# FFN row sums in the down projection: ScalarE negatives and accumulating transfers in place of GpSimd subtractions, another product order in the last chunk, and one more row block whose bias is added by transfers

## The chip, the cores and the metric

The kernel runs on one core of one Trainium2 chip. The metric is the device time of one execution in microseconds. The core's engines are TensorE (PE: matmuls; PEld: weight loads), VectorE (DVE), ScalarE (ACT), GpSimd (POOL) and SyncE (SP). Each has its own instruction queue and works through it in order. Transfers (DMA) are issued from SP's queue (q1 in the profile) and from POOL's queue (q0); accumulating transfers, which add what they read to their destination, are issued from POOL's.

## What is computed

One decoder layer on 512 positions of 2048 features, in float32. After a mixer (a short convolution group and an mLSTM group, concatenated and projected) and a first layer norm comes the part that matters here:

```python
def conv_ffn(x, w_up, w_ffn_conv, b_ffn_conv, w_down):
    hid = jnp.einsum('bsd,df->bsf', x, w_up)
    hid = causal_dwconv(hid, w_ffn_conv, b_ffn_conv)
    val, gate = hid[..., :D_FF], hid[..., D_FF:]
    return jnp.einsum('bsf,fd->bsd', jax.nn.silu(gate) * val, w_down)
...
        ff = conv_ffn(x, w_up[l], w_ffn_conv[l], b_ffn_conv[l], w_down[l])
        x = layer_norm(alpha * x + ff, ln2_g[l], ln2_b[l])
```

D_FF is 5632. The change touches the last product (the down projection by w_down) and the last layer norm.

## The kernel before

**Stages.** The program runs the mixer's input projections, the mLSTM chunks, the output projection, the first norm, the up projection with its convolution and gate (up to about 1720 us), then the down projection (about 1720 to 2148 us) and the last norm (to 2172 us). All large products split each float32 operand into a high and a low part and do three matmuls (`mm3`, lines 1779 to 1783).

**The down projection.** Its product is done by a Strassen-like scheme: each operand is cut into 2x2 blocks and seven products P1 to P7 stand for eight. The hidden rows were stored in DRAM (`h_dram`) by the up stage, and the contraction of 44 hidden tiles is cut into six chunks of 4, 4, 4, 4, 3, 3 pairs (`CHUNK_PAIRS`). In each chunk the seven products are done one after the other in the order P1 P2 P6 P5 P7 P3 P4 (`ORDER`); I call one product of one chunk a phase (index i), number the phases through as k = 7c + i, and call one pair of a phase a round (index s over all 154 rounds, `DOWN`). A round is 12 matmuls of 512 columns.

**Operands of a phase.** The weights come in four blocks (`da11`, `da12`, `da21`, `da22`, loaded by SP; some are summed by accumulating transfers of POOL, `down_s1` and `down_s3`, others by DVE, `down_s2` and `down_s4`). The hidden rows come in four blocks (`hb11`, `hb12`, `hb21`, `hb22`, `load_hidden` on SP) and four sums of them: t1 = hb12 - hb11 (for P5), t2 = hb22 - t1 (for P6), t3 = hb22 - hb12 (for P7), t4 = hb21 - t2 (for P4). In chunk 0 DVE does t1 and t2 (lines 1753 and 1758); all others are `tensor_tensor` subtractions on POOL (`down_t1` to `down_t4`, lines 702 to 725). t1 and t4 use the buffer `hy`, t2 overwrites `hb11`, t3 overwrites `hb12`.

**How a round is fed.** ACT walks the rounds: at a phase's first round `hid_split` writes the high part of the next phase's rows (line 1101), and at round s `down_split(s + 4)` writes the high part of a weight slot (line 1084); there are five slots, so ACT does this when PE starts round s. DVE walks the same rounds: `hid_lo_part` (lines 1663, 1666) and `down_lo_part` (line 1655) write the low parts, `add_out` (line 1698) adds the finished phase from PSUM into `acc`, and `out_stats` (line 1702) takes the norm's statistics in the last chunk. In chunk 0 the first touch of each quarter of `acc` is an ACT copy (line 1127). PE may start phase k when the adds of phase k - 2 are done (`down_product`: `pe.wait_ge(added, 2 * (k - 1))`).

**Queues.** POOL's order in chunk c is: t1, t2, the two `down_s3`, t3, t4, the two `down_s1` of the next chunk. Between chunks 0 and 2 POOL also issues four accumulating transfers of 1 MB each that add the residual to `acc` (`add_residual`, line 732); two of them, (1,1) and (1,0), stand at the end of chunk 0's list, and the second of these waits until the adds of phase 5 are done. SP's order for chunk c + 1 is: `hb11` (after t4 of chunk c), `da21`, `hb12`, `da11`, `hb22`, `da12`, `hb21`, `da22`.

**The end.** The norm's four row blocks are finished in the order `FIN` = 2, 3, 0, 1. For the first two (`BIAS_BY_DMA = 2`) the bias was written to `out` during the up stage (line 525); DVE multiplies by the gain (line 1718), ACT by the reciprocal deviation (line 1134), and POOL adds the rows onto `out` (line 761). For the last two DVE also adds the bias (line 1723) and SP stores the rows. `finish(0)` and `finish(1)` come on DVE after the last round's work and ahead of the adds of the last phase.

Of the kernel before, what the change touches and what calls it, by code (L numbers as in the profile page):

```python
# [25 lines left out]
NP = len(ORDER)  # L26
N_UP = NP * GROUPS
# [8 lines left out]
CHUNKS = len(CHUNK_PAIRS)  # L36
SLOT0 = [NP * sum(CHUNK_PAIRS[:c]) for c in range(CHUNKS + 1)]
# [17 lines left out]

FIN = [2, 3, 0, 1]
TAIL_PARTS = [(0, 1024), (1024, 2048)]
BIAS_BY_DMA = 2
# [72 lines left out]
def build(nc, x_t, x_rows, w_mix, w_out, w_up, w_down, b_gates, conv_w, gain, ln1_cols, ffn_conv,  # L131
          ln1_rows, ln2_rows, ident_in, head_rows_in, causal_in, out):
    ctx = ExitStack()
    with ctx:
# [131 lines left out]
        s2_out, s4_out = sem("s2_out"), sem("s4_out")  # L266
# [13 lines left out]
        s2_up, s4_up = sem("s2_up"), sem("s4_up")  # L280
# [12 lines left out]
        s2_down, s4_down = sem("s2_down"), sem("s4_down")  # L293
        t1_sum, t2_sum, t3_sum, t4_sum = sem("t1_sum"), sem("t2_sum"), sem("t3_sum"), sem("t4_sum")
        hc_lo = sem("hc_lo")
        down_hi, down_lo, down_done, half_done = sem("down_hi"), sem("down_lo"), sem("down_done"), sem("half_done")
# [58 lines left out]
        def down_target(k, u):  # L355
            th, fd = TARGET[ORDER[k % NP]]
            bank = (0 if k % 2 else 4) + 2 * u
            return (acc[:, 2 * th + u, 1024 * fd:1024 * fd + 1024], ps[:, bank:bank + 2, :].rearrange("p b n -> p (b n)"),
                    th, fd)

        def sums_after(s):
# [12 lines left out]
            return todo  # L374

# [33 lines left out]
        def _(sp):  # L409
# [48 lines left out]
            sp.wait_ge(s2_out, 4)  # L458
# [6 lines left out]
            sp.wait_ge(s4_out, 4)  # L465
# [98 lines left out]
            for c in range(CHUNKS - 1):  # L564
                sp.wait_ge(t4_sum, OUT_CHUNKS + c + 1)
                load_hidden(c + 1, 0, hb11)
                sp.wait_ge(down_lo, slot_no(c, 4, 0))
# [9 lines left out]
                sp.wait_ge(hc_lo, NP * c + 7)  # L577
                load_hidden(c + 1, 2, hb21)
# [18 lines left out]
        def _(pool):  # L597
# [23 lines left out]
            def out_s3(c, p):  # L621

                pool.wait_ge(s2_out, 4 * c + p + 2)
# [32 lines left out]
            def up_s3(m):  # L656

                pool.wait_ge(up_lo, NP * (m - 1) + 1)
                pool.wait_ge(s2_up, m)
# [3 lines left out]
            def up_s4(m):  # L663

                pool.wait_ge(up_lo, NP * (m - 1) + 2)
                pool.wait_ge(s2_up, m)
# [41 lines left out]
            def down_t2(c, g):  # L708
                pool.wait_ge(hb_in[3], 16 * (c + 1))
                pool.wait_ge(t1_sum, OUT_CHUNKS + c + 1)  # L710
                pool.wait_ge(hc_lo, NP * c + 1)
                pool.tensor_tensor(hb11[:, 0:g, :], hb22[:, 0:g, :], hy[:, 0:g, :], ALU.subtract).then_inc(t2_sum, 1)

            def down_t3(c, g):
                pool.wait_ge(hb_in[3], 16 * (c + 1))
                pool.wait_ge(t1_sum, OUT_CHUNKS + c + 1)
                if c == 0:
                    pool.wait_ge(down_lo, slot_no(0, 3, 0))
                pool.tensor_tensor(hb12[:, 0:g, :], hb22[:, 0:g, :], hb12[:, 0:g, :], ALU.subtract).then_inc(t3_sum, 1)

            def down_t4(c, g):
                pool.wait_ge(hb_in[2], 16 * (c + 1))
                pool.wait_ge(t2_sum, OUT_CHUNKS + c + 1)
                pool.wait_ge(hc_lo, NP * c + 4)
                pool.tensor_tensor(hy[:, 0:g, :], hb21[:, 0:g, :], hb11[:, 0:g, :], ALU.subtract).then_inc(t4_sum, 1)
# [39 lines left out]
        def _(act):  # L765
# [109 lines left out]
            def out_split(s):  # L875
# [16 lines left out]
                else:  # L892
                    act.wait_ge(s2_out if what == "P6" else s4_out, 4 * c + p + 1)
# [66 lines left out]
            def up_split(n):  # L960
# [11 lines left out]
                else:  # L972
                    act.wait_ge({"P6": s2_up, "P3": s4_up}[what], m if what == "P6" else 16 * m)
# [91 lines left out]
            def down_split(s):  # L1065

                c, i, p = DOWN[s]
                what = ORDER[i]
# [12 lines left out]
                else:  # L1081
                    act.wait_ge({"P6": s2_down, "P3": s4_down}[what], n + 1)
                src = (da11, da12, da21, da22, dx)[BLOCK[what]]
                act.activation(dslot_hi[s % DOWN_SLOTS][:, :], src[:, p, :], ACT.Copy).then_inc(down_hi, 1)

            def hid_split(c, i):

                what, g, k = ORDER[i], CHUNK_PAIRS[c], NP * c + i
# [7 lines left out]
                if what in ("P1", "P2", "P3"):  # L1096
                    act.wait_ge(hb_in[{"P1": 0, "P2": 2, "P3": 3}[what]], 16 * (c + 1))
                else:
                    act.wait_ge({"P6": t2_sum, "P5": t1_sum, "P7": t3_sum, "P4": t4_sum}[what], OUT_CHUNKS + c + 1)
# [13 lines left out]
            for s in range(N_DOWN):  # L1113
# [1082 lines left out]
```

## Time and profile before

| | us |
|---|---|
| median of 3 runs (lowest, highest) | 2170.28 (2167.21, 2173.6) |
| the profiled execution | 2173.76 |
| its span | 2171.9 |
| PE busy in the span | 2117.2 (97%) |
| DVE busy | 1592.0 (73%) |
| ACT busy | 949.6 (44%) |
| POOL busy | 265.7 (12%) |

The profiled execution is 3.5 us slower than the median of the runs, within their scatter. Busy shares are averages over stages with different limits, so what an edit is worth has to be read from its own stage: which engine PE waits for there, and what that engine waited for.

### The profile page before, as it was taken

Reading aid. Unit: us, or ns where it says so; the run is one execution under the profiler, and the core shown is the slowest. Engines: PE = TensorE matmul, PEld = TensorE weight load, DVE = VectorE, ACT = ScalarE, POOL = GpSimd, SP = SyncE. Lnnn points to the kernel's source line nnn. Section 1 sums busy time; section 2 is a strip of 40 time slices with the busy share of each in tenths; the row PEclk is TensorE's granted clock in tenths of the full one; section 3 lists DMA queues with packets and bytes.
Section 4 is the critical chain, followed back from the end, with each engine's and each line's share of the span. In section 5 each row is a group of like instructions: output and inputs, shape, how many; then the busy total and the mean of one; then the engine's idle time right before and its main releaser. Section 6 shows DMA issues by size and latency. Waiting matters only on the chain. (4 is left out here: it accounts for less than half of the span.)

```text
span 2171.9 us, 26843 instructions
## 1 busy us (share of the span) xinstructions
PE 2117.2 (97%) x10583; PEld 1793.4 (83%) x10583; DVE 1592.0 (73%) x1860; ACT 949.6 (44%) x1107; POOL 265.7 (12%) x241
## 2 busy tenths in 40 slices
PE   9999999999999998999999999999999999999995
PEld 7888888888888887788888888888888787888874
DVE  4354424423338997988888888888888788999998
ACT  4332222221123446555555555555555554444442
POOL 0000000000001304011111111111111023221220
PEclk9999999999999999999999999999999999999998
DMA  6222222242227626898888887887777887775463
GB/s 239 97 97 78 90 89 93 78 166 97 96 87 232 177 68 166 217 249 229 219 211 210 243 221 204 206 232 217 201 190 203 271 246 201 207 240 144 142 192 78
DMA packets 93754, 375.88 MB, mean 173 GB/s; under 512 B 8908, under 2 KB 21228, under 8 KB 80320
## 3 DMA queue, kind: packets, MB, share of 16 engines
q1 hardware_dynamic: 63328, 263.22, 34.3%
q0 software_dynamic: 30304, 110.99, 26.4%
q8 instruction: 82, 1.34, 0.2%
q14 instruction: 40, 0.33, 0.0%
HBM read 326.46 MB, written 26.21 MB: 162 GB/s over the span
## 5 line engine op out<-in xcount | busy, mean ns | idle before, releaser
L2062 PE MATMUL ps<-xb,slot_hi 128*128 128x512 f32 x2408 | 607.0, 394 | 11.7 <-DVE hid L1532 11.7
L2062 PEld LDWEIGHTS ps<-xb,slot_hi 128*128 128x128 f32 x2408 | 434.6, 190 | 91.9 <-issue 13.6
L2066 PEld LDWEIGHTS ps<-xb,slot_lo 128*128 128x128 f32 x2400 | 327.9, 191 | 23.6
L2066 PE MATMUL ps<-xb,slot_lo 128*128 128x256 f32 x2400 | 334.9, 282 | 0.0
L772 ACT ACTIVATE w_hi<-raw 128x2048 fp32r<-128x2048 f32 x56 | 107.4, 1918 | 424.4 <-PE ps L1783 421.9
L1154 DVE TENSOR_TENSOR w_lo<-raw,w_hi 128x2048 fp32r<-128x2048 f32 x55 | 125.9, 2289 | 213.7 <-ACT w_hi L772 213.7
L1781 PE MATMUL ps<-act_hi,w_hi 128*128 128x512 f32 x640 | 249.7, 390 | 0.0
L1783 PE MATMUL ps<-act_hi,w_lo 128*128 128x512 f32 x640 | 249.1, 389 | 0.0
L1782 PE MATMUL ps<-act_lo,w_hi 128*128 128x512 f32 x640 | 249.0, 389 | 0.0
L1501 DVE TENSOR_TENSOR slot_lo<-unit_odd,slot_hi 128x1024 fp32r<-128x1024 f32 x153 | 187.5, 1225 | 37.6 <-ACT slot_hi L974 37.4
L974 ACT ACTIVATE slot_hi<-unit_odd 128x1024 fp32r<-128x1024 f32 x154 | 163.1, 1060 | 108.6 <-PE ps L2066 75.6
L1501 DVE TENSOR_TENSOR slot_lo<-unit_even,slot_hi 128x1024 fp32r<-128x1024 f32 x147 | 179.6, 1222 | 36.9 <-ACT slot_hi L974 36.7
L974 ACT ACTIVATE slot_hi<-unit_even 128x1024 fp32r<-128x1024 f32 x147 | 155.8, 1060 | 94.4 <-PE ps L2066 76.5
L1781 PE MATMUL ps<-slot_hi,hc 128*128 128x512 f32 x372 | 145.7, 392 | 9.3 <-DVE acc L1698 5.4
L1532 DVE TENSOR_TENSOR hid<-hid,ps 128x256 f32<-128x256 f32 x301 | 126.2, 419 | 37.4 <-ACT hid L1008 30.4
L1783 PE MATMUL ps<-slot_hi,hc 128*128 128x512 f32 x372 | 144.8, 389 | 0.0
L1782 PE MATMUL ps<-slot_lo,hc 128*128 128x512 f32 x372 | 144.8, 389 | 0.0
L1008 ACT ACTIVATE hid<-ps 128x256 f32<-128x256 f32 x172 | 66.1, 384 | 175.6 <-PE ps L2066 175.3
L1781 PEld LDWEIGHTS ps<-act_hi,w_hi 128*128 128x128 f32 x640 | 120.1, 188 | 27.0 <-issue 2.3
L1783 PEld LDWEIGHTS ps<-act_hi,w_lo 128*128 128x128 f32 x640 | 120.1, 188 | 24.9
L1782 PEld LDWEIGHTS ps<-act_lo,w_hi 128*128 128x128 f32 x640 | 120.1, 188 | 24.7
L1542 DVE SCALAR_TENSOR_TENSOR yy<-hid,fc,yy 128x511 f32<-128x511 f32 (+1 forms) x172 | 128.6, 748 | 3.9 <-ACT yy L1020 0.9
(238 smaller groups left out, 3431.8 us busy)
## 6 DMA issues: line engine op xcount, KB each, us to landing
raw<-w_mix SPq DMA_DIRECT2D x56, 1024.0 KB, 4.9
unit_odd<-w_up SPq DMA_DIRECT2D x88, 512.0 KB, 6.5
unit_even<-w_up SPq DMA_DIRECT2D x84, 512.0 KB, 6.5
da<-w_down SPq DMA_DIRECT2D x16, 2048.0 KB, 12.6
unit_odd<-w_up POOLq DMA_DIRECT2D x44, 512.0 KB, 8.5
unit_even<-w_up POOLq DMA_DIRECT2D x42, 512.0 KB, 8.6
da<-w_down POOLq DMA_DIRECT2D x20, 1024.0 KB, 9.7
oa<-w_out SPq DMA_DIRECT2D x6, 2048.0 KB, 7.9
```

What stands on the lines that cost most here:

```text
L772: act.activation(w_hi[:, s % SPLIT, :], raw[:, s % RAW, :], ACT.Copy).then_inc(tile_hi, 1)
L974: act.activation(slot_hi[(n + 2) % 3][:, :], unit[m % 2][:, BLOCK[ORDER[i]], :], ACT.Copy).then_inc(up_hi, 1)
L1008: act.activation(hid[g % 2][:, t, 256 * half:256 * half + 256], ps[:, up_bank(m, i), 0:256], ACT.Copy).then_inc(hid_act, 1)
L1154: dve.tensor_tensor(w_lo[:, s % SPLIT, :], raw[:, s % RAW, :], w_hi[:, s % SPLIT, :].bitcast(F32), ALU.subtract).then_inc(tile_lo, 1)
L1501: dve.tensor_tensor(lo_slot(n)[:, :], unit[m % 2][:, BLOCK[ORDER[i]], :], slot_hi[(n + 2) % 3][:, :].bitcast(F32), ALU.subtract).then_inc( ...
L1532: dve.tensor_tensor(x, x, cross, ALU.add).then_inc(hid_dve, 1)
L1542: dve.scalar_tensor_tensor(yy[:, t, lag:SEQ], hid[g % 2][:, t, 0:SEQ - lag], fc[:, c + 2 - lag:c + 3 - lag], yy[:, t, lag:SEQ], ALU.mult, ...
L1781: pe.matmul(dst, a[0], b[0], start=first, stop=False, skip_group_check=onto)
L1782: pe.matmul(dst, a[0], b[1], start=False, stop=False, skip_group_check=onto)
L1783: return pe.matmul(dst, a[1], b[0], start=False, stop=last, skip_group_check=onto)
L2062: pe.matmul(bank, hi[:, P * j:P * j + P], xb[:, i, j, :, :].rearrange("p r t -> p (r t)"), start=fresh and j == 0, stop=False, skip_group_ ...
L2066: last = pe.matmul(bank[:, 256:512], lo[:, P * j:P * j + P], xb[:, i, j, 0, :], start=False, stop=j == 7, skip_group_check=not fresh)
```

## The change

1. **Row sums.** t1 of chunks 1 to 5, t2 of chunks 1 to 5, and t3 and t4 of all chunks leave POOL's arithmetic. ACT writes the negative of one operand (`negated`, called by `sum_starts` at the third round of phases 0, 2, 5 and 6), and POOL issues an accumulating transfer that adds the other operand from `h_dram` (`add_hidden`). At phase 6 ACT waits for the landed t1 of the next chunk before it negates it for t2.
2. **Queues.** On POOL t1 and t2 of chunk c + 1 stand at the end of chunk c's list, behind the residual transfers; t3 stands between the two `down_s3`. On SP the load of `hb21` moves ahead, next to `hb11`, since no sum reads it from SBUF any more.
3. **Last chunk.** Its products are done in the order P1 P5 P6 P3 P7 P2 P4. Rows 2 and 3 are then complete one phase earlier, and `out_var` and `finish` of them move to the third round of phase 5. The weight sum for P3 goes to `dx`, in earlier rounds.
4. **Bias.** `BIAS_BY_DMA` is 3: the third row block (row 0) gets its bias by a transfer to `out` in the up stage, ACT scales it and POOL adds it onto `out`.
5. Semaphores of weight sums are shared between stages (`s2_sum`, `s4_sum`); the same instructions count them.

```diff
+DOWN_ORDERS = [ORDER] * (CHUNKS - 1) + [("P1", "P5", "P6", "P3", "P7", "P2", "P4")]
-BIAS_BY_DMA = 2
+BIAS_BY_DMA = 3
...
+            if c == CHUNKS - 1:
+                return [("S4", c, a) for a in {(0, 2): [0], (1, 0): [1], (1, 1): [2]}.get((i, p), [])]
...
             for c in range(CHUNKS - 1):
-                sp.wait_ge(t4_sum, OUT_CHUNKS + c + 1)
+                sp.wait_ge(h_neg, negations(c, 4))
                 load_hidden(c + 1, 0, hb11)
+                load_hidden(c + 1, 2, hb21)
...
-                sp.wait_ge(hc_lo, NP * c + 7)
-                load_hidden(c + 1, 2, hb21)
...
-            def down_t1(c, g):
-                for b in range(2):
-                    pool.wait_ge(hb_in[b], 16 * (c + 1))
-                pool.wait_ge(hc_lo, NP * c)
-                pool.tensor_tensor(hy[:, 0:g, :], hb12[:, 0:g, :], hb11[:, 0:g, :], ALU.subtract).then_inc(t1_sum, 1)
...
+            def add_hidden(c, b, dst, done):
+                g = CHUNK_PAIRS[c]
+                t = 2 * sum(CHUNK_PAIRS[:c]) + (g if b >= 2 else 0)
+                pool.dma_start(dst[:, 0:g, :],
+                               h_dram[t:t + g, :, 256 * (b % 2):256 * (b % 2) + 256].rearrange("k p t -> p k t"),
+                               accum_op=ALU.add).then_inc(done, 16)
+            def down_t1(c):
+                pool.wait_ge(h_neg, negations(c, 1))
+                add_hidden(c, 1, hy, t124_in)
...
+            for i in range(2):
+                pool.wait_ge(h_out[i], 16 * (NF // 2))
             for c in range(CHUNKS):
                 g = CHUNK_PAIRS[c]
-                if c:
-                    down_t1(c, g)
-                    down_t2(c, g)
                 for p in range(0, g, 2):
                     down_s3(c, p)
-                down_t3(c, g)
+                    if p == 0:
+                        down_t3(c)
                 if c == 1:
                     add_residual(0, 1, NP)
-                down_t4(c, g)
+                down_t4(c)
                 if c == 0:
                     add_residual(0, 0, 2)
                 if c + 1 < CHUNKS:
...
                 if c == 0:
                     add_residual(1, 1, 5)
                     add_residual(1, 0, 6)
+                if c + 1 < CHUNKS:
+                    down_t1(c + 1)
+                    down_t2(c + 1)
...
+            def negated(dst, src, c):
+                g = CHUNK_PAIRS[c]
+                act.activation(dst[:, 0:g, :], src[:, 0:g, :], ACT.Copy, scale=-1.0).then_inc(h_neg, 1)
+            def sum_starts(c, i, p):
+                if p != 2:
+                    return
+                at_p5 = NP * c + DOWN_ORDERS[c].index("P5") + 1
+                if i == 0:
+                    if c == 0:
+                        act.wait_ge(t1_sum, OUT_CHUNKS + 1)
+                    act.wait_ge(hb_in[1], 16 * (c + 1))
+                    negated(hb12, hb12, c)
+                elif i == 2:
+                    if c:
+                        act.wait_ge(t124_in, sums_in(c, 2))
+                    else:
+                        act.wait_ge(t2_sum, OUT_CHUNKS + 1)
+                    act.wait_ge(hc_lo, at_p5)
+                    negated(hy, hb11, c)
+                elif i == 5 and c + 1 < CHUNKS:
+                    act.wait_ge(hb_in[0], 16 * (c + 2))
+                    act.wait_ge(hc_lo, NP * (c + 1))
+                    negated(hy, hb11, c + 1)
+                elif i == 6 and c + 1 < CHUNKS:
+                    act.wait_ge(t124_in, sums_in(c + 1, 1))
+                    act.wait_ge(hc_lo, NP * (c + 1) + 1)
+                    negated(hb11, hy, c + 1)
...
                 if s + DOWN_AHEAD < N_DOWN:
                     down_split(s + DOWN_AHEAD)
+                sum_starts(c, i, p)
...
+                if c == CHUNKS - 1 and i == 5 and p == 2:
+                    out_var(0, 8)
+                    out_var(1, 8)
+                    finish(0)
+                    finish(1)
...
-            out_var(0, 12)
-            out_var(1, 12)
-            finish(0)
-            finish(1)
             add_out(last_k, 0)
```

## Rows read from the trace of the kernel before

**Rows 1.** Page, part 1: busy us (share of the span) and instructions of an engine

```profile
PE 2117.2 (97%) x10583; PEld 1793.4 (83%) x10583; DVE 1592.0 (73%) x1860; ACT 949.6 (44%) x1107; POOL 265.7 (12%) x241
```

**Rows 2.** Timeline of PE, 1750 to 2149 us: start us, us, instruction [idle before <-releaser]

```profile
1809.39 0.47 PE L1781 MATMUL ps<-slot_hi,hc 128*128 128x512 f32 x1 [2.70 <-ACT acc L1127]
1822.29 0.47 PE L1781 MATMUL ps<-slot_hi,hc 128*128 128x512 f32 x1 [1.74 <-DVE acc L1698]
...
2037.77 0.47 PE L1781 MATMUL ps<-slot_hi,hc 128*128 128x512 f32 x1 [0.32 <-DVE acc L1698]
2087.23 0.47 PE L1781 MATMUL ps<-dslot_hi,hc 128*128 128x512 f32 x1 [0.23 <-DVE acc L1698]
2097.06 0.46 PE L1781 MATMUL ps<-slot_hi,hc 128*128 128x512 f32 x1 [1.42 <-DVE acc L1698]
2123.62 0.47 PE L1781 MATMUL ps<-slot_hi,hc 128*128 128x512 f32 x1 [1.72 <-DVE acc L1698]
...
2148.01 0.39 PE L1783 MATMUL ps<-dslot_hi,hc 128*128 128x512 f32 x1
```

**Rows 3.** Timeline of ACT, 1790 to 1807 us (end of chunk 0)

```profile
1790.41 1.07 ACT L1084 ACTIVATE slot_hi<-da 128x1024 fp32r<-128x1024 f32 x1 [1.65 <-PE ps L1783]
1793.13 1.06 ACT L1084 ACTIVATE slot_hi<-da 128x1024 fp32r<-128x1024 f32 x1 [1.65 <-PE ps L1783]
1804.46 1.06 ACT L1101 ACTIVATE hc<-hb 128x1024 fp32r<-128x1024 f32 x1 [10.28 <-DMA hb<-h_dram]
...
1806.38 1.01 ACT L1127 ACTIVATE acc<-ps 128x1024 f32<-128x1024 f32 x1
```

**Rows 4.** Timeline of POOL, 1793 us: the issue of residual transfer (1,0)

```profile
1793.16 1.20 POOL L732 DMA_DIRECT2D acc<-res_dram  x1 [10.68 <-DVE acc L1698]
```

**Rows 5.** Transfers issued at 1776.5, 1793.2, 1800.1, 1874.2, 853.1 us: KB, us from issue to landing

```profile
hb<-h_dram SPq DMA_DIRECT2D x1, 512.0 KB, 27.9
...
acc<-res_dram POOLq DMA_DIRECT2D x1, 1024.0 KB, 15.1
...
da<-w_down POOLq DMA_DIRECT2D x1, 1024.0 KB, 14.2
...
da<-w_down POOLq DMA_DIRECT2D x1, 1024.0 KB, 8.3
...
xb_slot<-x1b POOLq DMA_DIRECT2D x1, 1024.0 KB, 11.2
```

**Rows 6.** Windows of PE: stretch, us, busy (x), granted clock, DMA share, GB/s

```profile
863.00:867.00 4.00, 0.51 (x4) 0.94 1.00 254
867.00:870.00 3.00, 3.00 (x8) 0.51 1.06 276
...
999.00:1019.00 20.00, 20.00 (x115) 1.00 0.89 250
```

**Rows 7.** Transfers issued at 2077 us (two) and at 2153.5 us

```profile
ln_rows<-ln_rows SPq DMA_DIRECT2D x2, 1024.0 KB, 12.9
...
out<-acc POOLq DMA_DIRECT2D x1, 512.0 KB, 13.9
```

**Rows 8.** Timeline of DVE, 2087 to 2094 us: a slot's low part alone and beside t3

```profile
2087.01 1.21 DVE L1655 TENSOR_TENSOR slot_lo<-da,slot_hi 128x1024 fp32r<-128x1024 f32 x1
...
2090.15 3.36 DVE L1655 TENSOR_TENSOR slot_lo<-da,slot_hi 128x1024 fp32r<-128x1024 f32 x1
```

**Rows 9.** Timeline of DVE, 2133 us to its last instruction

```profile
2133.00 0.96 DVE L1663 SCALAR_TENSOR_TENSOR hc<-hy,hc 128x768 fp32r<-128x768 f32 x1 [1.33 <-ACT hc L1101]
...
2146.12 0.39 DVE L1707 BATCH_NORM_AGGREGATE mv<-bstat 128x2 f32<-128x24 f32 x2
...
2151.94 1.21 DVE L1698 TENSOR_TENSOR acc<-acc,ps 128x1024 f32<-128x1024 f32 x1
...
2156.66 1.28 DVE L1723 SCALAR_TENSOR_TENSOR acc<-acc,rstd,ln_rows 128x1024 f32<-128x1024 f32 x1
...
2167.61 1.28 DVE L1723 SCALAR_TENSOR_TENSOR acc<-acc,rstd,ln_rows 128x1024 f32<-128x1024 f32 x1
```

More of the change, by code:

```diff
@@ L374, in sums_after, with down_weights, negations, sums_in @@
             return todo
+        def down_weights(c, what):
+            if what == "P3":
+                return dx if c == CHUNKS - 1 else da12
+            return (da11, da12, da21, da22, dx)[BLOCK[what]]
+        def negations(c, t):
+            return 4 * c + {1: -1, 2: 0, 3: 1, 4: 2}[t]
+        def sums_in(c, t):
+            return 16 * (c + 1 if t == 3 else 3 * c + {1: -1, 2: 0, 4: 1}[t])
         def out_blocks(c):
@@ L892, in out_split @@
                 else:
-                    act.wait_ge(s2_out if what == "P6" else s4_out, 4 * c + p + 1)
+                    act.wait_ge(s2_sum if what == "P6" else s4_sum, 4 * c + p + 1)
                 act.activation(oslot_hi[s % OUT_SLOTS][:, :], out_weights(what)[:, p, :], ACT.Copy).then_inc(out_hi, 1)
@@ L972, in up_split @@
                 else:
-                    act.wait_ge({"P6": s2_up, "P3": s4_up}[what], m if what == "P6" else 16 * m)
+                    act.wait_ge({"P6": s2_sum, "P3": s4_up}[what], S2_UP + m if what == "P6" else 16 * m)
                 act.activation(slot_hi[(n + 2) % 3][:, :], unit[m % 2][:, BLOCK[ORDER[i]], :], ACT.Copy).then_inc(up_hi, 1)
@@ L1067, in down_split @@
                 c, i, p = DOWN[s]
-                what = ORDER[i]
+                what = DOWN_ORDERS[c][i]
                 if s < DOWN_SLOTS:
@@ L1097, in hid_split @@
                     act.wait_ge(hb_in[{"P1": 0, "P2": 2, "P3": 3}[what]], 16 * (c + 1))
+                elif c == 0 and what in ("P6", "P5"):
+                    act.wait_ge({"P6": t2_sum, "P5": t1_sum}[what], OUT_CHUNKS + 1)
                 else:
-                    act.wait_ge({"P6": t2_sum, "P5": t1_sum, "P7": t3_sum, "P4": t4_sum}[what], OUT_CHUNKS + c + 1)
+                    act.wait_ge(t3_in if what == "P7" else t124_in, sums_in(c, {"P6": 2, "P5": 1, "P7": 3, "P4": 4}[what]))
                 src = {"P1": hb11, "P2": hb21, "P6": hb11, "P5": hy, "P7": hb12, "P3": hb22, "P4": hy}[what]
@@ L1134, in scale_rows @@
                     act.activation(acc[:, c, a:b], acc[:, c, a:b], ACT.Copy, scale=rstd[:, c:c + 1]).then_inc(scaled, 1)
-            for f in range(BIAS_BY_DMA):
+            for f in range(2):
                 ln_sqrt(3 + f, FIN[f], FIN[f] + 1)
-            for f in range(BIAS_BY_DMA):
+            for f in range(2):
                 scale_rows(f)
-            for f in range(BIAS_BY_DMA, NS):
-                ln_sqrt(3 + f, FIN[f], FIN[f] + 1)
+            ln_sqrt(3 + 2, FIN[2], FIN[2] + 1)
+            scale_rows(2)
+            ln_sqrt(3 + 3, FIN[3], FIN[3] + 1)
         @block.vector
@@ L1675, in down_s2 @@
                 if c:
-                    dve.wait_ge(s4_down, sum(CHUNK_PAIRS[:c]))
+                    dve.wait_ge(s4_sum, S4_DOWN + sum(CHUNK_PAIRS[:c]))
                 else:
                     dve.wait_ge(up_done, N_UP - NP + 4)
-                dve.tensor_tensor(dx[:, p, :], da21[:, p, :], da11[:, p, :], ALU.add).then_inc(s2_down, 1)
+                dve.tensor_tensor(dx[:, p, :], da21[:, p, :], da11[:, p, :], ALU.add).then_inc(s2_sum, 1)
             def down_s4(c, p):
                 n = sum(CHUNK_PAIRS[:c]) + p
-                dve.wait_ge(s2_down, n + 1)
-                dve.wait_ge(down_lo, slot_no(c, 1, p) + 1)
-                dve.tensor_tensor(da12[:, p, :], da12[:, p, :], dx[:, p, :], ALU.add).then_inc(s4_down, 1)
+                dve.wait_ge(s2_sum, S2_DOWN + n + 1)
+                if c == CHUNKS - 1:
+                    if p == 0:
+                        dve.wait_ge(da_in[A12], 16 * (c + 1))
+                    dve.wait_ge(down_lo, slot_no(c, 2, p) + 1)
+                    dve.tensor_tensor(dx[:, p, :], da12[:, p, :], dx[:, p, :], ALU.add).then_inc(s4_sum, 1)
+                else:
+                    dve.wait_ge(down_lo, slot_no(c, 1, p) + 1)
+                    dve.tensor_tensor(da12[:, p, :], da12[:, p, :], dx[:, p, :], ALU.add).then_inc(s4_sum, 1)
             def add_out(k, u):
```

75 lines of the change are left out of this document (37 added, 38 removed).

## The prediction, made before the changed kernel was run

> **What bounds the kernel now.** I read the page's busy shares first: PE works 97% of the span, DVE 73% [rows 1]. The down projection is where the change acts, so next comes PE's timeline there: only six matmuls start after a visible wait, 2.70, 1.74, 0.32, 0.23, 1.42 and 1.72 us, 8.1 us in all [rows 2]. From 2123.62 us to the last matmul at 2148.01 lie nine rounds, so a round is 2.73 us, a phase of four rounds 10.9 and one of three 8.2 [rows 2]. Everything else in this stage is PE's own work, which the change does not touch. After PE ends DVE goes on alone to 2168.9 us, without a gap longer than a wait for a square root [rows 9]. So at most 8.1 us can be won under PE, and some of the 20 us behind it; nothing limits what can be lost.
>
> The six waits have two kinds of origin. The 2.70 us goes back along ACT's queue: ACT waited 10.28 us for the rows of P2 in chunk 1 and reached the first-touch copies behind it only at 1806.38 [rows 3]. Those rows are `hb21`, issued at 1776.5 and landed 27.9 us later [rows 5], at 1804.4. The other five are late adds of DVE. Beside t3 on POOL a low part took 3.36 us on DVE where 1.21 is usual [rows 8], just ahead of the 1.42 us wait; the 1.72 us wait stands behind P2's statistics and two weight sums in the last chunk.
>
> **Part 1, the removed subtractions and the earlier hb21.** The 3.36 us instruction becomes 1.21, and `hb21`, loaded in phase 2 where it was phase 5, ahead of the crowd, no longer holds ACT. Taken alone this would return the 2.70, the 1.74, the 0.32, the 0.23 and the 1.42.
>
> **Part 2, what takes their place at the change of chunks 0 and 1.** ACT now stops at round 2 of phase 6 until t1 of chunk 1 has landed. Behind that wait on ACT's queue stand the next weight slot (the one issued at 1793.13 [rows 3]), all later slots, P2's rows and the first-touch copies; DVE's low parts and then PE wait for those. POOL can issue t1 only behind the residual transfer that starts at 1793.16 [rows 4], which landed 15.1 us later [rows 5], at 1808.3. The transfer issued behind it at 1800.1 took 14.2 us where the same kind took 8.3 at a quiet time [rows 5]: it stood in line. It landed 6.0 us after the residual for 1 MB. t1 is half as large, 3.0 us by that; half of the 11.2 us of an accumulating transfer in rows of the same 1 KB is 5.6 [rows 5]. I take 3.7, since the 11.2 holds a start that is hidden here, and keep 0 to 6.5: t1 lands at T1 = 1812, ends 1808 and 1815.
>
> The Trainium skill, "DMA: Bandwidth & Descriptors", Queues, rings and completion order, says that each issuing queue has its own ring on every DMA engine, consumed in ring order, and that an engine alternates between rings. By that rule t1 waits for the residuals on POOL's ring but not for SP's loads, as the 14.2 against 8.3 us suggests; if transfers of one queue shared the engines instead, t1 would land near 1794.4 + 8.3 = 1802.7, and the sum would fall to that of the first rival or little above.
>
> From T1 the chain is: negative 1.07, the late slot 0.96 (two ACT steps took 1.92 [rows 3]), its low part 1.21, some 0.15 of signalling, together 3.4 us: PE gets round 3 of phase 7 at 1815.4. It had run out at 1809.39 - 2.70 - 2.73 = 1803.96 [rows 2], so it stands for 11.4 us. A stop in the up stage, with PE busy for 0.51 of 4.00 us, was followed by 3 us at a granted clock of 0.51, that is 1.2 in place of 2.4 GHz [rows 6]; I charge 1.7 us for that. Round 3 ends at 1819.8. P2's rows and both copies are done five ACT steps behind the slot, at 1818.9, in time. P2 then starts at 1819.8 and P6 10.9 later, at 1830.7. t2, issued at 1813.1, lands at 1821.4 if it takes 8.3, and the five DVE steps that P6 needs behind it end near 1828.5. P6 started at 1822.29 before [rows 2], so this place **costs 8.4 us** net of the 2.70 and 1.74 that it swallows. The ends of T1 give 4.4 to 11.4.
>
> **The other chunk changes.** In chunks 1 to 3 t1 is issued about 6.6 us into phase 5 with nothing of POOL ahead of it; ACT asks for it at 17.4. Up to 10.8 us of transfer are free, and the quiet price is at most 8.3 [rows 5]: nothing. Then t2 has from 18.5 to 32.7. Each negative costs ACT about 1.07 us; ACT waits 1.65 us of each round [rows 3], which hides it. On POOL the second `down_s3` stands behind t3's wait, and the first behind t2 and, in chunk 0, behind the last hidden stores; P7 wants both sums only in phase 4, some 30 us later, so they cost nothing. On SP `da21` stands behind `hb21`, at most the 8.3 us of a quiet 1 MB if that; its own wait lies in phase 4 and S2 wants it a phase later. At the change of chunks 4 and 5 phases are 8.2 us long. The third round of phase 5 begins at 2087.0 - 16.4 + 5.5 = 2076.1, slot and negative end at 2078.0. The norm's rows, issued at 2077, took 12.9 us [rows 7] and load the engines. For t1, now 384 KB, I bound the transfer by 4.2 (its share of the 11.2) and 12.9 and take 9, near the quiet 8.3: landed at 2087.0. The negative, P5's rows and DVE's five steps end 7.4 later, at 2094.4, ahead of P5's turn at 2095.2. t2 lands at 2087.9 + 8.3 = 2096.2, a microsecond behind ACT's demand, and P6 starts about 0.5 late. Five ACT or DVE steps are the whole cover here: at 12.9 for t1 P6 is 4.2 late.
>
> **Part 3, order of the last chunk.** P2's statistics leave phase 2, one weight sum leaves it too, so the 1.72 us wait goes. Of the 0.32 + 0.23 + 1.42 + 1.72 = 3.69 us [rows 2] 0.5 remain: **-3.2 us**, bounds -3.7 and +0.8. The two `finish` blocks, 5.8 us from 2146.12 to 2151.94 [rows 9], move ahead of the last adds, but DVE has no gap between 2133.00 and the end [rows 9] into which they could go: moving them wins nothing. The statistics moved into phase 4 fill its gap and run 0.95 us over.
>
> **Part 4, the third bias by transfers.** DVE drops two instructions of 1.28 us [rows 9], 2.56. ACT's two scalings lie beside DVE. The last of four accumulating transfers to `out` landed after 13.9 us [rows 7], standing behind its fellows; six must now drain, the last two issued some 8 us ahead of DVE's end, while the first four start 6 us earlier. I take them as just hidden; uncovered they cost up to 1.5. Part 4 with the 0.95 gives **-1.6 us**, bounds -2.6 and 0. The added 1 MB bias transfer in the up stage is free: PE was busy 20.00 of 20.00 us around the second one, issued at 1000.8, with the engines 0.89 busy [rows 6].
>
> **The sum.** 8.4 - 3.2 - 1.6 = +3.6 us. The profiled execution took 2173.76 with a span of 2171.9; it would become 2177.4 with a span of 2175.5. That execution lies 3.5 above the median of 2170.28, so for the median I add 3.6 to it: **2173.9**. About 0.3%, 6.5 us, can be told from no change here; this is less.
>
> **Rivals.** First, **the wait on t1 is covered**: the residual drains sooner, or t1 does not stand behind it, and lands by 1800.5, from where PE would still get its slot at 1803.96. For it: 8.3 us is all that 1 MB needs alone. Against it: POOL issues t1 no sooner than 1794, and the line ahead of it. Then the 4.4 us of the first two waits are won too: -4.4 - 3.2 - 1.6 = -9.2, 2161.1.
>
> Second, **sums in series**, ending slower: each sum transfer is as slow as the norm's rows beside it, 12.9 us. t2 of chunk 1 then lands at 1826 and P6 of that chunk starts 2.3 later still; the short chunks turn -3.2 into +0.8. 8.4 + 2.3 + 0.8 - 1.6 = +9.9, 2180.2. It decides from about 10 us per transfer in chunk 5. With the residual's 15.1 us for each, the longer chunks lose about 1 us apiece, chunk 1 another 2.2 and chunk 5 some 8.5: about 2194. For it: 512 KB of `hb21` took 27.9 us in a crowd. Against it: `hb21` leaves that crowd.
>
> Third, **the early half only**: T1 at 1808, 4.4 in place of 8.4: 2169.9. That is the lower end of the forecast's own range, 2168 to 2177.
>
> **Chances.** Forecast with the third case 0.60 (of it 0.50 within 0.3%, 0.10 above), covered wait 0.17, series 0.23. So faster by over 0.3%: 0.17; within: 0.50; slower: 0.33. The range runs from the covered wait to a little beyond the series at 12.9: 2161 to 2186, leaving out the 15.1 end and what lies below the first rival.
>
> **What the profile would show.** PE idle 11 us near 1804 to 1815, with ACT's negative of t2 (the one at phase 6) released by a transfer and the granted clock near 0.5 behind it; if that idle is under 3 us, the first rival holds. `add_hidden` at the end of chunk 0 landing 15 us or more after its issue. No DVE low part over 2 us in the stage. In chunk 5 one wait under 1 us at P6; 4 us there is the second rival. DVE's last instruction about 35.5 us behind the start of phase 5, against 37.1 before. The forecast is wrong if ACT is not held at phase 6, or if the transfers to `out` end more than 2 us behind SP's last store.

## The result, and the profile after

The changed kernel takes 2180.6 us (median of five runs, 2180.04 to 2183.86) where the kernel before takes 2170.28 (by now five runs, 2167.21 to 2173.6): 1.0048 times as long, with an interval of 1.0037 to 1.006. It is slower, by 10.3 us by the medians. The forecast was 2173.9. The time lies nearest to the second rival, sums in series, 2180.2.

The profiled execution took 2180.04 us, span 2178.3. Its page, parts 1 and 3 (busy engines; the transfers from POOL's queue, with packets, MB and share of 16 engines' time):

```profile
PE 2119.8 (97%) x10583; PEld 1796.4 (82%) x10583; DVE 1559.1 (72%) x1858; ACT 968.5 (44%) x1131; POOL 230.9 (11%) x243
...
q0 software_dynamic: 41184, 122.52, 29.4%
```

Beside [rows 1], DVE works 33 us less, ACT 19 us more and POOL 35 us less, as the change means it. PE's 2.6 us more is not more work: the same 10583 matmuls, some at a lower clock. POOL's queue moves 11.5 MB more (110.99 before).

PE's waits from the second chunk on, in its timeline (start us, us, instruction, [idle before <- releaser]), with its last matmul:

```profile
1811.03 0.80 PE L1847 MATMUL ps<-slot_hi,hc 128*128 128x512 f32 x1 [8.21 <-DVE slot_lo L1713]
...
2104.86 0.77 PE L1847 MATMUL ps<-slot_hi,hc 128*128 128x512 f32 x1 [5.43 <-DVE acc L1762]
...
2148.94 0.47 PE L1847 MATMUL ps<-slot_hi,hc 128*128 128x512 f32 x1 [0.68 <-issue]
...
2156.97 0.39 PE L1849 MATMUL ps<-dslot_hi,hc 128*128 128x512 f32 x1
```

Six waits of [rows 2] became three, but two of the three are long. ACT's timeline ahead of them (L1132 is the negative that is written for t2) and POOL's (L753 a residual, L728 the sum's transfer):

```profile
1807.71 1.06 ACT L1132 ACTIVATE hb<-hy 128x1024 f32<-128x1024 f32 x1 [17.40 <-DMA hy<-h_dram]
...
2097.53 0.85 ACT L1132 ACTIVATE hb<-hy 128x768 f32<-128x768 f32 x1 [7.88 <-DMA hy<-h_dram]
```
```profile
1791.65 1.18 POOL L753 DMA_DIRECT2D acc<-res_dram  x1 [10.34 <-DVE acc L1762]
1792.35 1.80 POOL L728 DMA_DIRECT2D hy<-h_dram  x1
...
2082.59 1.27 POOL L728 DMA_DIRECT2D hy<-h_dram  x1 [13.10 <-ACT hy L1132]
```

Both times ACT stands until t1 has landed. The first time the weight slot of PE's next round is behind it on ACT's queue. The second time it is the rows of P5, which stands second in the last chunk's new order and needs t1 itself: the 5.43 us wait is ahead of P5. The transfers of t1, at chunks 0 to 1, 3 to 4 and 4 to 5 (KB, us from issue to landing):

```profile
hy<-h_dram POOLq DMA_DIRECT2D x1, 512.0 KB, 15.3
...
hy<-h_dram POOLq DMA_DIRECT2D x1, 384.0 KB, 5.0
...
hy<-h_dram POOLq DMA_DIRECT2D x1, 384.0 KB, 14.9
```

The last two are equal in size and differ by 10 us. The windows tell why (us; busy engines; granted clock; DMA share; GB/s):

```profile
2020.00:2025.00 5.00, 5.00 (x24) 4.14 (x23) 3.78 (x4) 2.71 (x3) 1.27 (x1) 1.00 0.68 119
...
2083.00:2087.00 4.00, 4.00 (x19) 3.33 (x18) 4.00 (x5) 2.87 (x3) 0.87 (x1) 1.00 1.01 430
2087.00:2091.00 4.00, 4.00 (x19) 3.31 (x18) 4.00 (x5) 1.06 (x1) 0.00 (x0) 1.00 1.04 365
...
1811.00:1814.00 3.00, 2.98 (x7) 2.40 (x8) 3.00 (x3) 3.00 (x4) 0.54 (x1) 0.50 1.11 165
1814.00:1817.00 3.00, 3.00 (x10) 2.33 (x10) 2.65 (x3) 3.00 (x4) 0.45 (x1) 0.66 1.11 201
```

The quick one had the DMA engines at 0.68 of their time, the slow one at 1.01 and more: A22 (1.5 MB) and the norm's rows (2 x 1 MB) had been issued from SP at 2080.4 and 2080.8. The last two lines show the clock at 1.2 GHz (0.50) after the long stop, then rising. Behind the 5.43 us stop it is 0.50 and then 0.58, in two stretches of 2.5 us.

The end: DVE's last instruction starts 16.94 us behind the last matmul's start, 19.60 before [rows 9] (2167.61 - 2148.01).

```profile
2173.91 1.28 DVE L1787 SCALAR_TENSOR_TENSOR acc<-acc,rstd,ln_rows 128x1024 f32<-128x1024 f32 x1
```

### The profile page after: what moved, and what is told of

Read it like the earlier page. It is cut to its first block and busy times, and to the rows that moved or that the text cites. A ratio compares the mean times of both kernels' runs of the same rounds, so it can differ in the third digit from the quotient of the medians.

```text
span 2178.3 us, 26863 instructions
## 1 busy us (share of the span) xinstructions
PE 2119.8 (97%) x10583; PEld 1796.4 (82%) x10583; DVE 1559.1 (72%) x1858; ACT 968.5 (44%) x1131; POOL 230.9 (11%) x243
## 5 line engine op out<-in xcount | busy, mean ns | idle before, releaser
L2128 PE MATMUL ps<-xb,slot_hi 128*128 128x512 f32 x2408 | 605.2, 393 | 11.4 <-DVE hid L1590 11.3
L1559 DVE TENSOR_TENSOR slot_lo<-unit_even,slot_hi 128x1024 fp32r<-128x1024 f32 x147 | 179.7, 1222 | 37.5 <-ACT slot_hi L998 37.2
## 6 DMA issues: line engine op xcount, KB each, us to landing
da<-w_down SPq DMA_DIRECT2D x16, 2048.0 KB, 11.4
da<-w_down POOLq DMA_DIRECT2D x20, 1024.0 KB, 11.5
```

The lines of the kernel that those rows point to most:

```text
L1559: dve.tensor_tensor(lo_slot(n)[:, :], unit[m % 2][:, BLOCK[ORDER[i]], :], slot_hi[(n + 2) % 3][:, :].bitcast(F32), ALU.subtract).then_inc( ...
L2128: pe.matmul(bank, hi[:, P * j:P * j + P], xb[:, i, j, :, :].rearrange("p r t -> p (r t)"), start=fresh and j == 0, stop=False, skip_group_ ...
```

## The experiments

My first theory: the loss comes from ACT's in-order wait for a landed t1, at two places, the change of chunks 0 and 1 (t1 held by POOL's queue) and of 4 and 5 (t1 beside SP's loads). Rivals: the added transfers and ACT steps cost time wherever they stand; an accumulating transfer in rows of 1 KB is slow by itself; the new order or the third bias bring the loss. Each set of runs had its own runs of the kernel before, medians 2169.15 to 2169.51.

**1. The sums alone.** The kernel after with the last chunk's order and the third bias undone:

```diff
-DOWN_ORDERS = [ORDER] * (CHUNKS - 1) + [("P1", "P5", "P6", "P3", "P7", "P2", "P4")]
-BIAS_BY_DMA = 3
+DOWN_ORDERS = [ORDER] * CHUNKS
+BIAS_BY_DMA = 2
```

> The kernel after with the order of the last chunk and the third bias by transfers undone: only the sums by negatives and transfers, and the earlier load of P2's rows, are left. My theory (the sums cost about 5.6 us at the change of chunks 0 and 1 and 4.2 at that of 4 and 5, the tail gains 2.65 by itself, and the new order spares the 1.72 us wait): 9 to 11.5 us over before, 2179.5 to 2182, plus the waits of the old order: 2180 to 2184; in the trace the long waits near 1811 and 2105 as in after, and about 20.6 us of VectorE behind TensorE's end. Rival (the new order or the third bias bring the loss): at or under before, 2165 to 2171.

Measured: 2185.7, ratio 1.0076 (1.0063 to 1.009), 16.3 us over before. PE's waits:

```profile
1812.62 0.79 PE L1837 MATMUL ps<-slot_hi,hc 128*128 128x512 f32 x1 [8.40 <-DVE slot_lo L1710]
...
2106.70 0.76 PE L1837 MATMUL ps<-slot_hi,hc 128*128 128x512 f32 x1 [5.50 <-DVE acc L1753]
2135.54 0.47 PE L1837 MATMUL ps<-slot_hi,hc 128*128 128x512 f32 x1 [1.71 <-DVE acc L1753]
```

Both long waits are there without parts 3 and 4: the rival falls. (In the old order the second one is ahead of P2.) But the time is 1.7 us above the range. The 5.6 us in the theory were 8.21 of wait and some 2 of low clock, less the 2.70 and 1.74 us of [rows 2]; experiment 8 shows that this credit should not have been taken.

**2. Order and bias alone.** The kernel before with parts 3 and 4 and nothing else.

> The kernel before with only the order of the last chunk and the third bias by transfers. My theory: VectorE's tail behind TensorE shrinks by 2.65 us as in after, and the 1.72 us wait ahead of the last P3 goes: 3 to 4.5 us under before, 2166 to 2167.5. Rival (these two parts carry the loss of the whole change): over before, 2172 or more. Second rival (the tail's gain is given back by GpSimd's subtractions, still there, beside VectorE): within 1.5 us of before.

Measured: 2167.76, ratio 0.9994 (0.9985 to 1.0003). Parts 3 and 4 do no harm; the gain is smaller than expected and can't be told from none. In its trace the 1.72 us wait is gone, but 0.62 (2100.34) and 0.71 us (2134.08) stand in its place, and the three waits ahead of it in [rows 2] are still there, with 0.31, 0.23 and 1.40 us. In experiment 1, where the subtractions are gone and the old order stays, it is the other way: those three are gone and 1.71 us stands.

**3. t1 ahead of the residuals.** The kernel after, POOL's list at the end of chunk 0:

```diff
-                if c == 0:
-                    add_residual(1, 1, 5)
-                    add_residual(1, 0, 6)
                 if c + 1 < CHUNKS:
                     down_t1(c + 1)
                     down_t2(c + 1)
+                if c == 0:
+                    add_residual(1, 1, 5)
+                    add_residual(1, 0, 6)
```

> The kernel after, with one reordering on GpSimd's queue: at the end of chunk 0 the transfers for t1 and t2 of chunk 1 stand ahead of the two residual transfers, not behind them. In the trace of after, t1's source was negated at 1780.4 us, but its transfer was issued only at 1792.35, behind a residual that waits for VectorE, and landed at 1807.6; ScalarE stood 17.40 us and TensorE 8.21 us. My theory (the loss at this place is ScalarE's in-order wait for t1, held by the queue): t1 is issued near 1780.5 and lands before ScalarE asks at 1790.3, or within 3 us of that; the 8.21 us wait and the 1.8 us of low clock behind it go, at most 2 us stay: 8 to 10 us under after, 2170.5 to 2172.5. Rival (the loss comes from the added transfers and ScalarE steps as such, wherever they stand): within 2 us of after, 2179 to 2182. Second rival (the residuals, now later, hold VectorE's adds at P6 of chunk 1): the wait moves there, 2175 or more.

Measured: 2179.33, ratio 1.0046 (1.0032 to 1.006): nearly nothing, as the rivals had it. But not for their reasons. t1 was issued at 1781.76 and the 8.21 us wait is gone; PE works on without a stop. It stops one chunk later, and at the change of chunks 4 and 5, where nothing was changed, it still stops for 5.74 us (PE's timeline in chunk 2, then ACT's, then the transfers of t1 of chunks 1 and 2):

```profile
1880.86 0.50 PE L1847 MATMUL ps<-dslot_hi,hc 128*128 128x512 f32 x1 [0.79 <-DVE dslot_lo L1713]
1887.75 0.77 PE L1847 MATMUL ps<-slot_hi,hc 128*128 128x512 f32 x1 [3.86 <-DVE acc L1762]
```
```profile
1877.54 1.06 ACT L1132 ACTIVATE hb<-hy 128x1024 f32<-128x1024 f32 x1 [9.97 <-DMA hy<-h_dram]
```
```profile
hy<-h_dram POOLq DMA_DIRECT2D x1, 512.0 KB, 17.4
...
hy<-h_dram POOLq DMA_DIRECT2D x1, 512.0 KB, 19.6
```

t1 of chunk 1 took 17.4 us, though it no longer stood behind a residual; it landed at 1799.1, just in time. t1 of chunk 2 took 19.6 us (14.5 in after). From 1810 to 1870 the DMA engines are at 1.03 to 1.13 in every 10 us; in after the stop had given them a stretch at 0.57 (1830 to 1840). I read this as: the stall at chunk 1 was also the time in which the transfers caught up, and without it PE meets them in chunk 2. No run tests that reading by itself. SP's last wait, for the transfers to `out`, was 2.2 us in this profiled execution and none in that of after.

**4. The norm's rows later.** The kernel after, on SP:

```diff
+            sp.wait_ge(hc_lo, NP * (CHUNKS - 1) + 4)
             for r in range(2):
                 sp.dma_start(ln_rows[:, r, :], ...
```

> The kernel after, with the two loads of the norm's rows (1 MB) moved from 2080.8 us, just ahead of t1 of chunk 5, to phase 3 of chunk 5. In after t1 of chunk 5 took 14.9 us, ScalarE waited 7.88 us for it and TensorE 5.43 us behind that, with 2 us of low clock. My theory (t1 is slow because it shares the DMA engines with SyncE's loads): t1 takes 8 to 11 us, ScalarE waits under 4 us, TensorE under 2: 3.5 to 6 us under after, 2174.5 to 2177. Rival (a sum's transfer in rows of 1 KB is slow by itself, or the 1.5 MB of A22 issued at 2080 is enough to fill the engines): t1 stays at 13 us or more, the 5.43 us wait stays, 2179 to 2182.

Measured: 2175.49, ratio 1.0032 (1.002 to 1.0044), 5.1 us under after. t1 of chunk 5, and PE's waits in that chunk ahead of P5 and of P6 (the one of the change of chunks 0 and 1 stays, 8.59 us, and so does that ahead of the last phase, 0.69):

```profile
hy<-h_dram POOLq DMA_DIRECT2D x1, 384.0 KB, 9.9
```
```profile
2101.04 0.47 PE L1848 MATMUL ps<-slot_hi,hc 128*128 128x512 f32 x1 [0.43 <-DVE acc L1763]
2110.08 0.47 PE L1848 MATMUL ps<-dslot_hi,hc 128*128 128x512 f32 x1 [0.59 <-DVE acc L1763]
```

As the theory had it. The same 384 KB took 5.0, 9.9 and 14.9 us with little, 1.5 MB and 3.5 MB of SP's loads beside it; a transfer that is slow by itself is out. The Trainium skill, "DMA: Bandwidth & Descriptors", Issuing engines are not separate DMA queues, says that transfers issued by different engines run on the same 16 DMA engines and interleave; this trace agrees, 14.9 against 9.9 us for a transfer of POOL's by loads of SP's alone. The prediction had taken from the rings of that page that t1 does not wait for SP's loads; it does not have to stand in line behind them, but 2 MB more of them beside it made it 5.0 us longer.

**5. Both reorderings.**

> The kernel after with both reorderings: t1 and t2 of chunk 1 ahead of the residual transfers, and the norm's rows loaded in phase 3 of the last chunk. The first alone took the 8.21 us wait away but put 4.65 us of waits into chunk 2, where t1 then took 19.2 us with the DMA engines full; the second alone took the 5.43 us wait away. Theory (the two places are independent, and the wait in chunk 2 stays): 4 to 6.5 us under after, 2174 to 2176.5, as with the second alone or a microsecond less. Rival (with both places mended nothing is left): 2168 to 2171.

Measured: 2171.94, ratio 1.0011 (1.0002 to 1.002). The waits of chunk 2 stand, 1.33 and 3.84 us, as expected, and the two long ones are gone; the time is 2 us better than I said.

**6. ACT's wait alone.** The kernel after, but t2 is made another way: t2 = hb22 - hb12 + hb11, P1's rows plus t3. ACT negates `hb12` for t3 of the next chunk at the third round of phase 5, right behind the negative for t1, and has nothing to do for the sums at phase 6, where it waited for t1. POOL issues t3 behind t1 and ahead of t2, so t3 comes earlier than in after too:

```diff
             def down_t2(c):
-                pool.wait_ge(h_neg, negations(c, 2))
-                add_hidden(c, 3, hb11, t124_in)
+                g = CHUNK_PAIRS[c]
+                pool.wait_ge(t3_in, sums_in(c, 3))
+                pool.wait_ge(hc_lo, NP * c + 1)
+                pool.dma_start(hb11[:, 0:g, :], hb12[:, 0:g, :], accum_op=ALU.add).then_inc(t_in, 16)
...
                 elif i == 5 and c + 1 < CHUNKS:
...
                     negated(hy, hb11, c + 1)
-                elif i == 6 and c + 1 < CHUNKS:
-                    act.wait_ge(t124_in, sums_in(c + 1, 1))
-                    act.wait_ge(hc_lo, NP * (c + 1) + 1)
-                    negated(hb11, hy, c + 1)
+                    act.wait_ge(hb_in[1], 16 * (c + 2))
+                    negated(hb12, hb12, c + 1)
```

> The kernel after with one thing changed: t2 of the next chunk is P1's rows plus t3 by a transfer from SBUF to SBUF, so ScalarE has no wait on t1 in the middle of its queue; the residuals stand ahead of t1 again, and the norm's rows are loaded at 2080 us as in after. Theory (the in-order wait alone turns slow transfers into TensorE's waits): the 8.21 us and the 5.43 us waits go, what is left is a late P5 or P6 by 0 to 3 us at each of the two places: 2164 to 2169. Rival (the two reorderings did the work, and the new way to t2 only finished it): 2173 to 2178.

Measured: 2180.41, ratio 1.0055 (1.0041 to 1.0068), no better than after. Here my theory fell. PE's long waits, and ACT's ahead of them (L1130 writes the high part of a phase's rows):

```profile
1824.43 0.76 PE L1847 MATMUL ps<-slot_hi,hc 128*128 128x512 f32 x1 [7.12 <-DVE acc L1762]
2103.23 0.77 PE L1847 MATMUL ps<-slot_hi,hc 128*128 128x512 f32 x1 [4.71 <-DVE acc L1762]
```
```profile
1817.44 1.06 ACT L1130 ACTIVATE hc<-hb 128x1024 fp32r<-128x1024 f32 x1 [12.63 <-DMA hb<-hb]
...
2096.63 0.85 ACT L1130 ACTIVATE hc<-hy 128x768 fp32r<-128x768 f32 x1 [7.89 <-DMA hy<-h_dram]
```

The wait in the middle of ACT's queue is gone at both places. In chunk 1 PE stands later for nearly as long, at P6, which needs t2: t3 was issued behind the residual at 1794.2 and took 17.9 us, and t2 followed it. In chunk 5 PE stands where it stood in after, ahead of P5: t1 took 14.9 us again, and P5's own rows wait for it. So the in-order wait is where the lateness showed in chunk 1, and in chunk 5 it added little (5.43 against 4.71 us); the size comes from when the chain of transfers starts and how long it takes.

**7. All three.** Both reorderings and t2 from t3.

> As the kernel with both reorderings, but ScalarE no longer waits in mid-queue for a landed sum: t2 is formed as P1's rows plus t3 by a transfer from SBUF to SBUF in place of the negative of t1 plus rows from memory, with as many transfers of the same sizes. Theory (the transfers' slowness reaches TensorE only through ScalarE's in-order wait): no ScalarE wait on a transfer over 2 us ahead of a round in demand, the 3.86 us wait of chunk 2 goes, 2165 to 2171. Rival (the added transfers fill the DMA engines, and whatever is behind them is late all the same, with t1 itself or the weights): 2173 to 2177, with PE waits of the same length at P5, P6 or at a weight slot.

Measured: 2163.92 (2163.1 to 2167.42), ratio 0.9976 (0.9967 to 0.9986): faster than both kernels, by 0.24% of the kernel before. From 1735 to 2135 us (the columns of the windows above), this kernel, then after, then the kernel before, profiled once more:

```profile
1735.00:2135.00 400.00, 398.33 (x1753) 328.34 (x1752) 350.69 (x314) 210.61 (x212) 56.33 (x48) 1.00 0.82 213
```
```profile
1735.00:2135.00 400.00, 386.36 (x1682) 318.35 (x1681) 332.12 (x293) 206.26 (x208) 56.80 (x47) 0.98 0.82 213
```
```profile
1735.00:2135.00 400.00, 396.20 (x1742) 325.98 (x1741) 375.27 (x309) 193.97 (x191) 92.97 (x47) 1.00 0.66 187
```

PE's only waits in this stretch are 0.35 us at 1735.73, 0.62 at 2098.76 (P6 of chunk 5) and 0.70 at 2132.46. The transfers are no quicker (t3 of chunk 1 took 19.2 us and of chunk 2 19.2) and as many (DMA share 0.82, 213 GB/s, as in after): so the added traffic by itself does not hold PE. Against experiment 5, from which only the way to t2 (with t3's earlier start) differs, the time falls by 8.0 us and the waits of chunk 2 are gone, though t1 of chunk 2 still takes 17.5 us: there it was ACT's in-order wait that carried the lateness to PE. ACT's waits on transfers are all ahead of a round that is not yet due:

```profile
ACT hc L1131 <- DMA hb<-hb: 4.3, 2, 2.3
...
ACT hc L1131 <- DMA hy<-h_dram: 3.0, 1, 3.0
```

What the change was good for on DVE stands beside it: DVE's low parts take 1222 ns in the mean, where beside POOL's subtractions they took 1380 (the same group of this kernel, then of before, 1735 to 2135 us: count, busy us, mean ns):

```profile
L1714 DVE TENSOR_TENSOR slot_lo<-da,slot_hi 128x1024 fp32r<-128x1024 f32 x76 | 92.8, 1222 | 15.0 <-ACT slot_hi L1112 15.0
```
```profile
L1655 DVE TENSOR_TENSOR slot_lo<-da,slot_hi 128x1024 fp32r<-128x1024 f32 x76 | 104.7, 1380 | 9.5 <-ACT slot_hi L1084 9.3
```

**8. The waits of [rows 2] near 1809 and 1822.** In experiment 2's trace neither stood, though nothing was changed there. So two runs: the kernel before with P2's rows loaded early, as in the change,

```diff
                 load_hidden(c + 1, 0, hb11)
+                load_hidden(c + 1, 2, hb21)
...
-                sp.wait_ge(hc_lo, NP * c + 7)
-                load_hidden(c + 1, 2, hb21)
```

> The kernel before, with one load moved: P2's rows of the next chunk are fetched in phase 2 of the chunk, beside P1's, as the change does. In the trace of before TensorE lost 2.70 and 1.74 us at the change of chunks 0 and 1 because these rows landed late; in the trace of the kernel before with parts 3 and 4 alone neither wait stands, though nothing was changed there. First theory (these waits belong to some executions only, and that profiled execution of before, 3.5 us above its median, was one of them): at most 2 us under before, 2167.5 to 2169.5. Rival (they are in every execution of before and this load is their cause): 2.7 to 4.4 us under before, 2165 to 2166.8. Second rival (the earlier load crowds the transfers of phase 2): over before.

Measured: 2169.02, ratio 1.0 (0.9991 to 1.0009). And the kernel before, as it is, profiled again:

> The kernel before, unchanged, profiled once more. Theory (the 2.70 and 1.74 us waits near 1809 and 1822 belonged to the one execution that was profiled): neither is there, the transfer of P2's rows lands sooner than 27.9 us or is not waited for, and the time is within 2 us of the median of 2169.2. Rival (they are in every execution): both are there again.

Measured: 2166.82, span 2165.0. All waits of PE from 1750 us on, and the last matmul:

```profile
1750.19 0.47 PE L1781 MATMUL ps<-slot_hi,hc 128*128 128x512 f32 x1 [0.20 <-DVE acc L1698]
...
2030.94 0.47 PE L1781 MATMUL ps<-slot_hi,hc 128*128 128x512 f32 x1 [0.31 <-DVE acc L1698]
2080.42 0.47 PE L1781 MATMUL ps<-dslot_hi,hc 128*128 128x512 f32 x1 [0.23 <-DVE acc L1698]
2090.23 0.47 PE L1781 MATMUL ps<-slot_hi,hc 128*128 128x512 f32 x1 [1.37 <-DVE acc L1698]
2116.74 0.47 PE L1781 MATMUL ps<-slot_hi,hc 128*128 128x512 f32 x1 [1.70 <-DVE acc L1698]
...
2141.16 0.39 PE L1783 MATMUL ps<-dslot_hi,hc 128*128 128x512 f32 x1
```

The 2.70 and 1.74 us are not there; the others are, to 0.05 us. P2's rows landed after 21.6 us instead of 27.9, ACT waited 4.0 us for them instead of 10.28, and that is hidden. (The 0.20 us at 1750.19 has its like in the first trace, 0.17 at 1752.00, which [rows 2] and the prediction leave out.) Experiment 2's trace, where this load is unchanged too, agrees, and of the 67 runs of the kernel before in the result and in the sets above only two took 2173 us or more. So 4.4 us of the trace I predicted from belonged to that execution.

**9. Everything but the sums.** The kernel before with parts 3 and 4 and the early load.

> The kernel before with the order of the last chunk, the third bias by transfers and the earlier load of P2's rows, but with the sums left where they were, GpSimd's and SyncE's subtractions: everything of the change except the sums. Theory (the sums by transfers carry the whole loss): 2 to 4 us under before, 2165.5 to 2167.5, and 13 to 15 us under after. Rival (some other part carries it): within 3 us of after.

Measured: 2166.97, ratio 0.9992 (0.9983 to 1.0001). Within the theory's range, 13.6 us under after: the sums carry the loss. (The subtractions left in place are GpSimd's and, in chunk 0, VectorE's; the expectation names SyncE by mistake.) Experiment 7, from the same set of runs, is 3.0 us faster than this by the medians, and eight of its nine runs lie below the median here. So not all of what it gains over the kernel before comes from the order and the bias; how much of the 3.0 us is the early sums and how much the later load of the norm's rows was not told apart. At the very end SyncE waited for the transfers onto `out`:

```profile
SPq L601 <- DMA out<-acc: 2.0, 1, 2.0
```

**10. The third bias, once more.** Experiment 7 with that bias given back to DVE.

```diff
-BIAS_BY_DMA = 3
+BIAS_BY_DMA = 2
...
             ln_sqrt(3 + 2, FIN[2], FIN[2] + 1)
-            scale_rows(2)
```

> The fastest kernel so far (both reorderings and t2 without ScalarE's wait, 2163.92) with the third row block's bias given back to VectorE. Prediction's term: the bias by transfers spares two VectorE steps of 1.28 us, 2.56 in all, if its transfers are hidden; SyncE's last wait on them was 0, 2.2, 0.8, 0, 2.0, 0 and 1.5 us in the seven traces that have it, 0.9 in the mean. Theory (the gain is 2.56 less what is uncovered): 1 to 2 us slower than with it, 2164.9 to 2166. Rival (fully hidden): 2.5 us slower, 2166.4. Second rival (always uncovered): the same time, within 0.5.

Measured: 2165.53, ratio 0.9981 (0.9972 to 0.999), 1.6 us slower than experiment 7 by the medians, as the theory had it; but the two ratios' intervals overlap, so the step is not shown to be worth anything.

## Where the prediction held and where it failed

The range, 2161 to 2186, holds the time, but the likeliest case, within 0.3% of before, did not come; a case with a chance of 0.23 did.

Two profiled executions without the odd waits give the account, after against before profiled again (spans 2178.3 and 2165.0, 13.3 apart). The second round of the down projection begins 1.2 us later (1727.47 against 1726.31). From there to the last matmul after takes 429.50 us and before 414.85, 14.65 more: 8.21 + 5.43 + 0.68 of waits in, 0.20 + 0.31 + 0.23 + 1.37 + 1.70 = 3.81 out, which leaves 4.1 for the lower clock behind the two long stops. (Behind each of them some eleven matmuls start 0.43 us apart where 0.23 is usual, 2.3 to 2.5 us per stop.) From the last matmul to the end of the span it is 2.5 shorter. 1.2 + 14.65 - 2.5 = 13.3. By the medians the difference is 10.3 to 11.4, since this second execution of before lay 2.7 us under the median of its set and that of after 0.6 under its own.

- **Chunk 0 to 1: the mechanism was right.** ACT stood at phase 6 for a transfer, t1 landed 15.3 us after its issue, PE stopped, the clock fell. T1 was 1807.6 (taken 1812, early end 1808), PE stood 8.21 us (taken 11.4) and the clock took 2 to 2.5 (taken 1.7); P6 started without a wait. The step that failed was the credit: 8.4 was net of 2.70 and 1.74 us that the second execution of before doesn't have. Gross, 12.8 was taken and 10.2 to 10.7 measured; with nothing to set against it, that is more than 8.4. That profiled execution's 3.5 us above the median was known, and the sum carried it over as an offset; it was in good part this very stall.
- **Chunk 4 to 5: the price of t1 failed.** The step took 9 us between bounds of 4.2 and 12.9; it was 14.9. The bounds came from single transfers, the higher one being the norm's own rows, but t1 stands beside those and A22 at once, 3.5 MB. The place was wrong too: the prediction expected t2 to be late for P6, but t1 was late for P5. Its chain for P5 held: 7.4 us from the landing of t1 at 2097.5 give 2104.9, and PE started at 2104.86; by this chain 12.9 us for t1 would have held P5 as well. The point named for the second rival, about 10 us per transfer in chunk 5, held: at 9.9 (experiment 4) the waits ahead of P5 and P6 are 0.43 and 0.59 us, at 14.9 the one ahead of P5 is 5.43. With the clock this place cost 7.5 to 8 instead of 0.5.
- **Part 3** was to win 3.2 as the net of four waits. Three of them, 1.97 us, go with the subtractions and not with the order: they stand in experiment 2 and are gone in experiment 1. The order takes away the 1.72 us and brings waits of its own, 0.62 and 0.71 in experiment 2 and 0.68 ahead of the last phase of after. And the 0.5 that was to remain became t1's delay.
- **Part 4 and the tail** were to win 1.6: 2.5 in the trace, near the better bound. Its transfers are hidden only in some executions: SP's last wait for them was 0 in after and up to 2.2 us in others.
- **Part 1**: the removed subtractions give what was said, no DVE low part over 1.3 us. The earlier `hb21` gives nothing that can be measured (experiment 8).
- **Chunks 1 to 3** were to cost nothing: right, PE has no wait there, though t1 took 14.5 and 14.2 us where at most 8.3 was taken; ACT waited 4.88 and 4.55 us for it. Only the longer phases hid the error, and experiment 3 shows how little was left.
- **The rivals.** Series came within 0.4 us of the time, and that is partly luck. It named what happened, transfers made slow by the loads beside them, but its +9.9 holds 2.3 us for P6 of chunk 1, which was not late, and the credit of 4.4 us; against these it took chunk 5 for about half of what it cost. The covered wait, of the first rival, came about at its place with one edit (experiment 3), but a time near its 2161.1 only with three together (2163.92).

What stays open: experiments 3, 5 and 7 differ in whether chunk 2 waits, but how much of t1's 19.6 us there is SP's loads and how much the weight sums ahead of it on POOL's queue (issued at 1847.5 and 1848.2, landed 15.2 and 25.9 us later) was not told apart. Nor was experiment 7 run with the norm's rows at their old place, nor experiment 6 with the old order of the last chunk, in which P5 comes fourth and t1 has more time.

## What to carry to other kernels

In this kernel a sum that moved from an engine to a transfer needed three things at once: an issue early enough, a transfer time priced with all loads that will be in flight beside it, and no engine queue that waits for it ahead of work that is due. Any one of them alone moved the wait or won a part, and all three turned +0.5% into -0.2%. Before crediting a change with a wait that it removes, see whether that wait is in a second execution of the kernel before. And when products change places, look which of them needs a late operand itself: here P5, moved to the second place, met t1.

## What the runs showed of the hardware

- An accumulating transfer of 384 KB in 1 KB rows: 5.0 us with the DMA engines at 0.68, 9.9 beside 1.5 MB of loads, 14.9 beside 3.5 MB; 512 KB up to 19.6 with the engines at 1.03 to 1.13 for 60 us.
- The same load of 512 KB (`hb21`) took 27.9 and 21.6 us in two executions of one kernel; 4.4 us of PE's time hung on that.
- After stops of 5.4 and 8.2 us the granted clock was 0.50 (1.2 GHz) over 2.5 and 3 us, 0.58 and 0.66 in the mean of the next 2.5 and 3 us, and 1.00 behind them: 2 to 2.5 us lost each time, beside the stop.
- Taking the subtractions from GpSimd made VectorE's unchanged instructions faster, 1380 to 1222 ns in the mean of the low parts.
